# Every second transfer of the FF1 and FF2 weights issued from ScalarE's queue in place of SyncE's

## The chip, the cores and the metric

The kernel runs on all 8 cores of one Trainium2 chip. The metric is the device time of the slowest core in microseconds, the median of several runs. Core 2i + half computes 128 of the 512 tokens (block i) and one half of the output columns; no core talks to another.

## The reference

One transformer block in float32 with 512 tokens, width 2048 and feed-forward width 8192:

```python
mod = silu(c) @ w_ada + b_ada                     # shift1, scale1, gate1, shift2, scale2, gate2
h = modulate(rms_norm(x, g_mix), shift1, scale1)
proj = h @ w_in                                   # q, k, v, f_logit, u_g, v_g
attn = forgetting_attention(q, k, v, f_logit + b_f)
sgu = chunked_spatial_gating(gelu(u_g), gelu(v_g), g_sgu, w_s, b_s)
x = x + gate1 * (concatenate([attn, sgu]) @ w_out)
h2 = modulate(rms_norm(x, g_ffn), shift2, scale2)
x = x + gate2 * (square(relu(h2 @ w_ff1)) @ w_ff2)   # FF1, then FF2
```

## The kernel before

All weights come from HBM as one stream of units of 128x2048 float32 (1 MiB each) in the order of the list PLAN, into a ring of 8 slots (`raw`). PLAN has 240 places; FF1 has 64 units from place 140 on, FF2 32 units behind it, with four units of gate2 among them. SyncE issues every transfer: place p goes out when place p-4 (p-3 for the last 16) has landed and the unit that had the slot before is used up. ScalarE rounds each unit in two halves into `w_hi` (four halves deep), VectorE makes the remainder `w_lo`, and TensorE does three matmuls for each 128x128 block (high by high, high by low, low by high) into one PSUM bank. Every engine walks PLAN in order; between two units ScalarE also does the work that its list puts there: behind the last OUT unit the second norm and `h2`, in FF1 the relu and the rounding of `ff`. Units of `ada` kind are consumed by VectorE alone.

Of the kernel before, what the change touches and what calls it, by code (L numbers as in the profile page):

```python
# [55 lines left out]
def transfers():  # L56

    plan = []

    def ada_pair(g):  # L60
        return [("ada", m, t) for t in (2 * g, 2 * g + 1) for m in ("shift1", "scale1")]

    late = [("ada", m, t) for m in ("gate1", "shift2", "scale2") for t in range(KC)]
    plan.extend(ada_pair(0))
    for g in range(KC // 2):
        following = ada_pair(g + 1) if g + 1 < KC // 2 else late[0:4]
        plan.append(following[0])
        plan.append(("w", "KV", g))
        plan.extend(following[1:])
    at = 4  # L70
    for name, each in (("Q0", (0, 3, 0, 1)), ("Q1", (0, 1, 1, 1)), ("K1", (4, 4, 4, 4)), ("V1", (4, 4, 4, 4)),
                       ("VG0", (0, 1, 0, 1)), ("VG1", (0, 0, 1, 0)), ("U0", (0, 1, 0, 0)), ("U1", (1, 0, 0, 0)),
                       ("OUT", (0,) + (0,) * 15)):
        for u, more in enumerate(each):
            plan.append(("w", name, u))
            plan.extend(late[at:at + more])
            at += more
    assert at == len(late)

    plan.extend(("ada", "gate2", t) for t in range(KU))  # L80
    for u in range(KQ * DFF // N):
        plan.append(("w", "FF1", u))
    for u in range(2 * FFK // KU):
        plan.append(("w", "FF2", u))
        if u in GATES_BEHIND:
            plan.append(("ada", "gate2", KU + GATES_BEHIND.index(u)))
    return plan
# [13 lines left out]
def place(plan):  # L101

    free, slots = [0] * RING, []
    landed = used = 0

    def take():
        slot = free.index(min(free))
        at = max(landed, free[slot] + 1) + 1
        free[slot] = 10 ** 6
        return slot, at  # L110

    for unit in plan:
        if unit[1] == "KV" and unit[2] % 2:
            used = max(used, landed + 1) + NB
            slots.append(slots[kept])
            free[slots[kept][0]] = free[slots[kept][1]] = used
            continue
        slot, landed = take()
        if unit[1] == "KV":
            kept = len(slots)  # L120
            other, landed = take()
            used = max(used, landed + 1) + NB
            slots.append((slot, other))
            continue
        if unit[0] == "ada":
            free[slot] = landed + 1
        else:
            used = max(used, landed + 1) + (NB if unit[1] in ("K1", "V1") else 1)
            free[slot] = used
        slots.append((slot, slot))  # L130
    return slots
# [7 lines left out]
PLAN = transfers()  # L139
UNITS = stored_units(PLAN)  # L140
STORED = {unit: n for n, unit in enumerate(UNITS)}
SLOT = place(PLAN)
BRINGS = [not (unit[1] == "KV" and unit[2] % 2) for unit in PLAN]


def loads(p, hf=0):

    return sum(BRINGS[n] for n in range(p + 1) if SLOT[p][hf] in SLOT[n])
# [11 lines left out]
def halves_done(name, u):  # L160

    return 2 * (W_OF[name, u] + 1)
# [8 lines left out]
def window(p):  # L171

    return 4 if p < len(PLAN) - 16 else 3


def occupant(p, hf):

    before = [n for n in range(p) if SLOT[p][hf] in SLOT[n]]
    return PLAN[before[-1]] if before else None


def ada_done(m, t):

    return ADA_OF[m, t]


def block_program(nc, stream, c_in, x_in, x_own, vecs_in, w_f, b_f, span_in, w_s_t, b_s, out):
    with ExitStack() as ctx:
# [3 lines left out]
        def over(*tensors):  # L192

            early = ExitStack()
            made = [sb(name, shape, dt, early) for name, shape, dt in tensors]
            early.close()
            return made

        def sem(name):
            return ctx.enter_context(nc.semaphore(name))  # L200
# [43 lines left out]
        raw, = over(("raw", [P, RING, KU, N], F32))  # L244
# [20 lines left out]

        c_one, = over(("c_one", [1, D], F32))
        _, x_mixed = over(("under_mixed", [P, D - HALF], F32), ("x_mixed", [P, HALF], I32))
        span, = over(("span", [P, S], F32))
        vg, vn, zt = over(("vg", [P, N], F32), ("vn", [P, N], F32), ("zt", [P, 2, N], F32))
# [23 lines left out]
        raw_in = [sem(f"raw_in{i}") for i in range(RING)]  # L293
# [4 lines left out]
        half_used = sem("half_used")  # L298
        kv_summed = sem("kv_summed")
        ada_summed = sem("ada_summed")  # L300
# [104 lines left out]
        @block.sync  # L405
        def _(sp):

            for b in range(NB):
                sp.dma_start(x_tok[:, b, :], x_in[b]).then_inc(x_loaded[b], 16)  # L409
            for p, unit in enumerate(PLAN):  # L410
                if not BRINGS[p]:
                    continue
                if p >= window(p):

                    before = p - window(p)
                    for hf in range(2):
                        sp.wait_ge(raw_in[SLOT[before][hf]], 16 * loads(before, hf))
                for hf, name in enumerate(("K0", "V0") if unit[1] == "KV" else unit[1:2]):
                    old = occupant(p, hf)
                    if old is not None:  # L420

                        if old[0] == "w":
                            sp.wait_ge(half_used, halves_done(*old[1:]))
                        else:
                            sp.wait_ge(ada_summed, ada_done(*old[1:]))
                    src = stream[STORED["w", name, unit[2] // 2] if unit[1] == "KV" else STORED[unit]]
                    sp.dma_start(raw[:, SLOT[p][hf], :, :], src).then_inc(raw_in[SLOT[p][hf]], 16)
                if p == 1:
                    sp.dma_start(vecs[:, :], vecs_in).then_inc(vecs_loaded, 16)
                if p == RING - 1:  # L430

                    sp.wait_ge(c_spread, 4)
                    sp.dma_start(wf_raw[:, :, :], w_f).then_inc(small_loaded, 16)
                    sp.dma_start(bf_col[:, :], b_f).then_inc(small_loaded, 16)
                    sp.dma_start(span[0:H, :], span_in[0:H, :]).then_inc(small_loaded, 16)
                    sp.dma_start(span[64:65, :], span_in[H:H + 1, :]).then_inc(small_loaded, 16)
            for n in range(2):
                first, end = Y_PARTS[n][0]
                if n == 0:
                    sp.wait_ge(raw_in[SLOT[-1][0]], 16 * loads(len(PLAN) - 1))  # L440
                sp.wait_ge(y_ready, n + 1)
                sp.dma_start(out[:, N * n + first:N * n + end], y[:, n, first:end]).then_inc(y_stored, 16)
            sp.wait_ge(y_stored, 48)
# [37 lines left out]

        @block.scalar
        def _(act):
            def round_unit(s, name, u):
                w = W_OF[name, u]
                for hf in range(2):
                    half = 2 * w + hf
                    part = 2 * (u % 2) if name == "KV" else 2 * hf
                    act.wait_ge(raw_in[SLOT[s][hf]], 16 * loads(s, hf))
                    if half >= HALVES:  # L490

                        act.wait_ge(half_used, half + 1 - HALVES)
                    act.activation(w_hi[:, half % HALVES, :, :], raw[:, SLOT[s][hf], part:part + 2, :],  # L493
                                   ACT.Copy).then_inc(w_rounded, 1)
# [212 lines left out]
            for s, unit in enumerate(PLAN):  # L707
# [5 lines left out]
                if name == "FF2" and u in FINE:  # L713
                    round_chunks(s, u)
                else:
                    round_unit(s, name, u)
# [925 lines left out]
```

## Time and profile before

| | |
|---|---|
| median of 3 runs | 777.74 us (776.87 to 780.29) |
| the profiled execution's own time | 780.07 us |
| its span on the slowest core | 778.2 us (cores: 770.1 to 778.2 us) |
| busy PE / DVE / ACT | 673.0 / 645.2 / 442.6 us |
| DMA queue q1 (SyncE's) | 256.41 MB, 96.9% of 16 engines' span |
| HBM read | 257.06 MB, 331 GB/s over the span |
| chain that ended last | DMA raw<-in_stream 68%, PE 19%, DVE 10% |

Times are microseconds from the first instruction of the core. PE is TensorE, PEld its weight loads, DVE VectorE, ACT ScalarE, SP SyncE; a "q" behind a name (SPq) is the engine as an issuer of DMAs. The chain follows the work that ended last back to what released each step. Shares are averages over stages with different limits, so a stage is read by its own stretch of time. L423 and L425 are the two waits for a slot's former occupant in SyncE's program, L493 the rounding of half a unit on ScalarE.

### The profile page before, as it was taken

What the parts mean: (1) busy time and instruction counts of PE and PEld (TensorE: products, weight loads), DVE (VectorE), ACT (ScalarE), POOL (GpSimd) and SP (SyncE); (2) the same over time, 40 slices, a digit from 0 to 9 for tenths busy, and PEclk for the clock granted to TensorE, in tenths of its full rate; (3) what the DMA queues carried; (4) which work ended last, traced back from release to release, by engine and by line L of the source; (5) the groups of instructions that cost most, each with busy time, mean ns of one, the idle gap of its engine ahead of it and who ended that gap; (6) DMA issues with size and microseconds to landing.
All of it is one profiled execution on the core that took longest, in us unless ns stands there. A gap on an engine that the chain in (4) does not pass through costs nothing.

```text
span 778.2 us, 7962 instructions; the slowest of 8 cores (770.1 to 778.2 us)
## 1 busy us (share of the span) xinstructions
PE 673.0 (86%) x2808; PEld 528.2 (68%) x2808; DVE 645.2 (83%) x670; ACT 442.6 (57%) x615; POOL 32.7 (4%) x35
## 2 busy tenths in 40 slices
PE   4368786788699799879999987999999999888897
PEld 2256575565576588656878766888888877666675
DVE  1868979878998888777998688899999878888877
ACT  5722234247722343256866668788888777564665
POOL 1000000000000000010000000011011111000000
PEclk9779899899999999977888887999999999999999
DMA  8999999999999999999999899999999999999995
GB/s 266 342 332 338 342 346 346 333 341 349 339 339 339 344 345 335 341 329 333 343 336 342 288 317 317 313 342 341 344 336 336 344 344 347 328 347 339 344 344 193
DMA packets 36221, 258.10 MB, mean 332 GB/s; under 512 B 4043, under 2 KB 4555, under 8 KB 4949
## 3 DMA queue, kind: packets, MB, share of 16 engines
q1 hardware_dynamic: 35746, 256.41, 96.9%
q10 hardware_dynamic: 436, 1.19, 0.5%
q8 instruction: 22, 0.36, 0.2%
q14 instruction: 17, 0.14, 0.1%
HBM read 257.06 MB, written 0.52 MB: 331 GB/s over the span
## 4 chain that ended last, share of the span: by engine, by line
DMA 68%; PE 19%; DVE 10%; issue 1%; ACT 1%; SPq 0%; DVEq 0%; ACTq 0%
DMA raw<-in_stream 68%; PE bank L1201 6%; PE bank L1202 6%; PE bank L1203 6%; DVE w_lo L848 4%; DVE raw L863 4%; PE bank L1413 1%; ACT w_hi L493 0%; SPq L409 0%; DVE h_lo L903 0%; DVE diag L926 0%; DVE vn L1002 0%; PE bank L1231 0%; PE bank L1224 0%; PE bank L1232 0%
## 5 line engine op out<-in xcount | busy, mean ns | idle before, releaser
L848 DVE TENSOR_TENSOR w_lo<-raw,w_hi 128x1024 fp32r<-128x1024 f32 x290 | 352.3, 1250 | 80.2 <-ACT w_hi L493 76.6
L493 ACT ACTIVATE w_hi<-raw 128x1024 fp32r<-128x1024 f32 x290 | 297.8, 1054 | 164.6 <-DMA raw<-in_stream 118.8
L1201 PE MATMUL bank<-w_hi,h_hi 128*128 128x512 f32 x608 | 255.8, 421 | 74.3 <-DVE w_lo L848 63.6
L1202 PE MATMUL bank<-w_hi,h_lo 128*128 128x512 f32 x608 | 248.8, 409 | 0.0
L1203 PE MATMUL bank<-w_lo,h_hi 128*128 128x512 f32 x608 | 247.9, 408 | 0.0
L863 DVE SCALAR_TENSOR_TENSOR raw<-raw,c_row 128x2048 f32<-128x2048 f32 x88 | 200.8, 2297 | 20.3 <-DMA raw<-in_stream 20.2
L1201 PEld LDWEIGHTS bank<-w_hi,h_hi 128*128 128x128 f32 x608 | 121.1, 199 | 114.0 <-DVE w_lo L848 67.6
L1203 PEld LDWEIGHTS bank<-w_lo,h_hi 128*128 128x128 f32 x608 | 121.6, 200 | 27.0
L1202 PEld LDWEIGHTS bank<-w_hi,h_lo 128*128 128x128 f32 x608 | 121.6, 200 | 23.5
L512 ACT ACTIVATE xhat<-xhat,mod,a 128x512 f32<-128x512 f32 x16 | 12.2, 808 | 77.2 <-DVE a L896 77.2
L1201 PE MATMUL bank<-w_hi,ff_hi 128*128 128x512 f32 x100 | 41.8, 418 | 12.6 <-DVE w_lo L848 12.6
L1203 PE MATMUL bank<-w_lo,ff_hi 128*128 128x512 f32 x100 | 40.2, 402 | 0.0
L1202 PE MATMUL bank<-w_hi,ff_lo 128*128 128x512 f32 x100 | 40.2, 402 | 0.0
L479 POOL TENSOR_TENSOR relu<-relu 128x512 f32<-128x512 f32 x16 | 27.0, 1688 | 300.6 <-ACT relu L674 300.6
L1201 PEld LDWEIGHTS bank<-w_hi,ff_hi 128*128 128x128 f32 x100 | 19.4, 194 | 21.3 <-issue 15.7
L1203 PEld LDWEIGHTS bank<-w_lo,ff_hi 128*128 128x128 f32 x100 | 19.5, 195 | 4.3
L1202 PEld LDWEIGHTS bank<-w_hi,ff_lo 128*128 128x128 f32 x100 | 19.4, 194 | 3.8 <-issue 0.2
L855 DVE TENSOR_TENSOR w_lo<-raw,w_hi 128x512 fp32r<-128x512 f32 x28 | 17.5, 687 | 3.9 <-ACT w_hi L505 3.9
L505 ACT ACTIVATE w_hi<-raw 128x512 fp32r<-128x512 f32 x28 | 15.4, 620 | 6.4 <-DMA raw<-in_stream 6.4
L587 ACT ACTIVATE prob<-bank,neg_max 128x512 f32<-128x512 f32 x8 | 5.5, 688 | 23.0 <-DVE neg_max L972 23.0
L475 POOL TENSOR_TENSOR ws<-ws,mask 128x1024 f32<-128x1024 f32 x1 | 2.7, 2695 | 338.5 <-DMA ws<-in_w_s_t 338.5
L597 ACT ACTIVATE prob_t<-bank 128x512 f32<-128x512 f32 x8 | 4.8, 600 | 20.0 <-PE bank L1360 20.0
(164 smaller groups left out, 549.1 us busy)
## 6 DMA issues: line engine op xcount, KB each, us to landing
raw<-in_stream SPq DMA_DIRECT2D x240, 1024.0 KB, 12.1
x_tok<-in_x SPq DMA_DIRECT2D x4, 1024.0 KB, 11.9
ws<-in_w_s_t ACTq DMA_DIRECT2D x1, 512.0 KB, 9.8
x<-in_x_own ACTq DMA_DIRECT2D x1, 512.0 KB, 14.4
out<-y SPq DMA_DIRECT2D x1, 256.0 KB, 2.1
out<-y SPq DMA_DIRECT2D x1, 128.0 KB, 1.8
out<-y ACTq DMA_DIRECT2D x1, 128.0 KB, 1.8
vecs<-in_vecs SPq DMA_DIRECT2D x1, 65.0 KB, 20.2
```

The lines of the kernel that those rows point to most:

```text
L479: pool.tensor_tensor(relu[:, n % 2, :], relu[:, n % 2, :], relu[:, n % 2, :], ALU.mult).then_inc(relu_squared, 1)
L493: act.activation(w_hi[:, half % HALVES, :, :], raw[:, SLOT[s][hf], part:part + 2, :], ACT.Copy).then_inc(w_rounded, 1)
L505: act.activation(w_hi[:, half % HALVES, kk % 2, :], raw[:, SLOT[s][0], kk, :], ACT.Copy).then_inc(chunk_rounded, 1)
L512: act.activation(xhat[:, :, k, :], xhat[:, :, k, :], ACT.Identity, bias=mod[:, k:k + 1], scale=a1[:, k:k + 1]).then_inc(h_full, 1)
L587: act.activation(prob[:, hd % 2, :], bank[6][:, :], ACT.Exp, bias=neg_max[:, hd:hd + 1], accum_out=row_sum[:, hd:hd + 1]).then_inc(exps, 1)
L848: dve.tensor_tensor(w_lo[:, SLOT[s][hf], part:part + 2, :], raw[:, SLOT[s][hf], part:part + 2, :], w_hi[:, half % HALVES, :, :].bitcast(F3 ...
L855: dve.tensor_tensor(w_lo[:, SLOT[s][0], kk, :], raw[:, SLOT[s][0], kk, :], w_hi[:, (first + kk // 2) % HALVES, kk % 2, :].bitcast(F32), AL ...
L863: dve.scalar_tensor_tensor(out=w, in0=w, scalar=1.0, in1=c_row[:, :], op0=ALU.mult, op1=ALU.mult, accum_out=ada_sum[:, at:at + 1]).then_in ...
L1201: pe.matmul(dst, lhsT=hi, rhs=wh, start=start, stop=False)
L1202: pe.matmul(dst, lhsT=lo, rhs=wh, start=False, stop=False)
L1203: return pe.matmul(dst, lhsT=hi, rhs=wl, start=False, stop=stop)
L1413: pe.matmul(bank[6 + j % 2][:, :], lhsT=ones[:, :], rhs=diag[:, at:at + HH, :].rearrange("p k n -> p (k n)"), start=True, stop=True).then_ ...
```

## The change

A function says which places ScalarE issues: odd p whose place p-4 is a unit of FF1 or FF2, the last ten places excepted. SyncE skips those. ScalarE issues place s+4 in its rounding of unit s, right behind its wait for the landing of unit s and ahead of its wait for a free half of `w_hi`. The wait for the slot's former occupant is kept. The semaphores, slots, sources and sizes stay as they are.

```diff
+def issued_by_act(p):
+
+    return p % 2 == 1 and 4 <= p < len(PLAN) - 10 and PLAN[p - 4][1] in ("FF1", "FF2")
...
         def _(sp):
...
             for p, unit in enumerate(PLAN):
-                if not BRINGS[p]:
+                if not BRINGS[p] or issued_by_act(p):
                     continue
...
         def _(act):
+            def fetch(p):
+
+                old, slot = occupant(p, 0), SLOT[p][0]
+                if old[0] == "w":
+                    act.wait_ge(half_used, halves_done(*old[1:]))
+                else:
+                    act.wait_ge(ada_summed, ada_done(*old[1:]))
+                act.dma_start(raw[:, slot, :, :], stream[STORED[PLAN[p]]]).then_inc(raw_in[slot], 16)
+
             def round_unit(s, name, u):
                 w = W_OF[name, u]
                 for hf in range(2):
                     half = 2 * w + hf
                     part = 2 * (u % 2) if name == "KV" else 2 * hf
                     act.wait_ge(raw_in[SLOT[s][hf]], 16 * loads(s, hf))
+                    if hf == 0 and issued_by_act(s + 4):
+                        fetch(s + 4)
                     if half >= HALVES:
 
                         act.wait_ge(half_used, half + 1 - HALVES)
```

## Rows read from the trace of the kernel before

**Rows 1.** Stretches: us; busy PE, PEld, DVE, ACT, POOL; clock; DMA share; GB/s

```profile
460.00:470.00 10.00, 6.70 (x29) 5.74 (x29) 8.36 (x12) 2.95 (x9) 0.00 (x0) 0.72 1.02 334
470.00:480.00 10.00, 6.33 (x28) 5.40 (x28) 8.17 (x11) 9.88 (x21) 0.00 (x0) 0.71 1.00 347
480.00:490.00 10.00, 9.62 (x36) 7.59 (x36) 9.10 (x8) 7.45 (x8) 0.00 (x0) 0.80 0.83 285
490.00:500.00 10.00, 10.00 (x43) 8.27 (x42) 8.25 (x8) 7.50 (x8) 1.60 (x1) 0.89 0.96 302
...
520.00:610.00 90.00, 90.00 (x413) 74.46 (x412) 84.64 (x72) 73.74 (x79) 11.74 (x8) 1.00 1.00 340
610.00:770.00 160.00, 145.71 (x614) 113.41 (x613) 130.58 (x128) 103.74 (x121) 11.03 (x6) 0.98 0.99 339
```

**Rows 2.** Waits of SyncE's queue, 430 to 778 us: total us, times, longest

```profile
SPq L423 <- PE bank L1203: 91.9, 32, 7.3
```

**Rows 3.** DMA issues of the page: KB each, median us to landing

```profile
raw<-in_stream SPq DMA_DIRECT2D x240, 1024.0 KB, 12.1
```

## The prediction

> Where the change acts, the stream of weights and TensorE take turns as the limit. From 520 to 610 us TensorE is never idle, and from 610 us on the stream sets the pace: the DMA engines are 0.99 busy at 339 GB/s and TensorE works 145.71 of 160 us [rows 1]. At 339 GB/s one transfer of 1 MiB takes about 3.1 us, so whatever the stream loses in FF1 comes back at the end in full.
>
> Before, SyncE issues place p once p-4 has landed and its slot is free, which it still does while ScalarE is held up; 32 of its waits ended on TensorE freeing a slot [rows 2]. The ring then lets the stream run 8 places ahead of TensorE. Now an odd place is issued only when ScalarE reaches place p-4 in its own program. With four halves of w_hi, ScalarE reaches p-4 when TensorE is half through p-6, so an odd place is issued some 2.5 places later when the ring is full. ScalarE also does the second norm and h2 around 460 to 480 us, while the stream runs at 334 and 347 GB/s [rows 1]. There, by my estimate, places u5 and u7 of FF1 come 8 to 12 us later, and the DMA engines go idle for some of it. The mean lead falls from 8 places to about 6.75: 1.25 places of 3.1 us are 3.9 us. The stream was already short of work for 2.1 us of 480 to 500 us (busy 0.83 and 0.96) [rows 1], and part of the loss may fall into that gap; I take 1 us off. Once ScalarE waits for the stream, four transfers are in flight as before, landing in about 12 us [rows 3], and a second queue brings no bandwidth where the engines are already 0.99 to 1.00 busy. Sum: 777.7 + 3.9 - 1.0 = 780.6 us.
>
> The strongest way to the other side: two queues overlap the ends of transfers, and 1.5% more bandwidth over the 290 us from 480 us on takes off 4.4 us, more than the loss of lead: about 776 us, or 773.5 us if no lead is lost.
>
> I predict 780.6 us, 8 times in 10 between 775.5 and 786. Faster by over 0.5%: 0.13; within 0.5%: 0.47; slower by over 0.5%: 0.40.

## The result and the profile after

The changed kernel took 782.46 us (median of 19 runs, 778.89 to 789.12) and the kernel before 778.24 us (median of 19 runs, 776.15 to 798.43). The ratio is 1.0061, with a 95% interval from 1.0039 to 1.0084: about 4.7 us slower. In some executions of either kernel the cores of a die run at a lower clock and some per cent longer, and all ratios and intervals here compare the other executions alone, so they need not be the quotient of two medians. The runs of the changed kernel also fall into two groups: 12 lie between 778.9 and 783.7 us (median 780.7), 7 between 786.2 and 789.1 us, while 18 of the 19 runs before lie between 776.2 and 781.4 us. So part of the 4.7 us comes from long executions, and why a third of them is long isn't shown. The two profiled executions hardly differ in length (780.52 us after, 780.07 us before), so the traces show how the work moved, and the size of the loss has to come from timed runs.

The page of the changed kernel, its DMA queues (packets, MB, share of 16 engines), the chain of work that ended last, two groups of instructions (busy us, mean ns, idle before) and the DMA issues. Lines behind the new code are 16 higher than before:

```profile
q1 hardware_dynamic: 29842, 213.42, 81.0%
q10 hardware_dynamic: 6340, 44.19, 16.6%
...
DMA 77%; DVE 12%; PE 7%; ACT 2%; issue 1%; SPq 0%; DVEq 0%; ACTq 0%
...
L509 ACT ACTIVATE w_hi<-raw 128x1024 fp32r<-128x1024 f32 x290 | 291.7, 1051 | 168.9 <-DMA raw<-in_stream 130.4
L1217 PE MATMUL bank<-w_hi,h_hi 128*128 128x512 f32 x608 | 260.3, 428 | 68.8 <-DVE w_lo L864 60.6
...
raw<-in_stream SPq DMA_DIRECT2D x199, 1024.0 KB, 12.3
raw<-in_stream ACTq DMA_DIRECT2D x41, 1024.0 KB, 12.4
```

41 of 240 places moved to ScalarE's queue (q10). A transfer takes as long from issue to landing on either queue, 12.3 and 12.4 us, and nearly as long as before (12.1 us) [rows 3]. The chain that ended last is still mostly the stream: 77% now, 68% before.

The same stretches of core 7 as in [rows 1], from the changed kernel:

```profile
460.00:470.00 10.00, 5.78 (x34) 5.54 (x35) 9.93 (x10) 7.86 (x17) 0.00 (x0) 0.84 0.92 303
470.00:480.00 10.00, 9.36 (x35) 7.26 (x34) 8.13 (x8) 9.10 (x13) 0.00 (x0) 0.84 0.84 297
480.00:490.00 10.00, 10.00 (x46) 8.29 (x45) 9.11 (x8) 8.00 (x10) 1.60 (x1) 1.00 1.01 301
490.00:500.00 10.00, 10.00 (x48) 8.26 (x47) 9.36 (x10) 8.28 (x10) 1.14 (x1) 1.00 0.99 332
520.00:610.00 90.00, 87.00 (x376) 66.08 (x376) 77.33 (x66) 63.90 (x73) 7.95 (x8) 1.00 0.99 337
610.00:770.00 160.00, 146.70 (x613) 112.28 (x612) 132.95 (x129) 102.65 (x121) 6.80 (x6) 0.98 0.98 332
```

Two things moved. The DMA engines now run short at 460 to 480 us (0.92 and 0.84 busy, against 1.02 and 1.00), where they ran short a little later before. And between 520 and 610 us TensorE now stands idle for 3.0 us, where it was never idle. The granted clock of core 7 differs too: 0.81 from 420 to 460 us in the first trace and 1.00 from 420 to 450 us here, where TensorE's dip at the second norm begins before 460 us. So its two traces can't simply be subtracted. Over all eight cores, the packets of the trace sum to a median of 167.9 MB received by 500 us before and 167.15 MB after, and by 610 us to 205.35 and 204.45 MB: a lag of 0.9 MB, or 2.6 us at 340 GB/s. The last place lands 2.2 us later as a mean of the eight cores (768.9 us, before 766.7), and the cores end 2.7 us later (777.3 us, before 774.6): in this pair of traces the stream itself ends later.

SyncE's waits on core 7 from 430 to 778 us (total us, times, longest), which answer [rows 2]:

```profile
SPq L428 <- DMA raw<-in_stream: 248.9, 51, 7.2
SPq L428 <- PE bank L1219: 31.6, 6, 6.4
```

A slot that TensorE had yet to free ended 6 of its waits, 32 before. But this is no effect of the change alone. SyncE now issues fewer places, and the 32 belong to an execution in which TensorE of cores 6 and 7 was granted a clock of 0.81 from 420 to 460 us; the other six cores had 1 to 10 such waits before (core 1: 8) and 4 to 6 after (core 1: 4). Core 1 before, then after:

```profile
SPq L423 <- PE bank L1203: 21.6, 8, 4.0
```

```profile
SPq L428 <- PE bank L1219: 22.5, 4, 6.4
```

So on six of the eight cores the ring was hardly ever full before the change. For the odd places 153 to 201, all in FF1, the trace has both the time at which TensorE freed the slot and the time at which place p-4 landed. Before, the slot came last for 0 or 1 of these 25 places on cores 0 to 5, and for 10 and 8 of them on cores 6 and 7. After the change ScalarE issued each of them on every core within 0.02 us (median) of the landing of p-4: there it isn't late at all.

ScalarE's own timeline shows what two queues did to the order of arrival. Core 1 of the changed kernel (start us, us, engine, line, instruction, idle time before it and what ended it):

```profile
528.03 0.33 ACTq L496 DMA_DIRECT2D raw<-in_stream  x1
528.41 2.01 ACT L509 ACTIVATE w_hi<-raw 128x1024 fp32r<-128x1024 f32 x2 [2.10 <-DMA raw<-in_stream]
...
530.80 2.00 ACT L509 ACTIVATE w_hi<-raw 128x1024 fp32r<-128x1024 f32 x2
...
534.35 0.34 ACTq L496 DMA_DIRECT2D raw<-in_stream  x1
534.73 3.90 ACT L509 ACTIVATE w_hi<-raw 128x1024 fp32r<-128x1024 f32 x4 [1.44 <-DMA raw<-in_stream]
540.11 0.33 ACTq L496 DMA_DIRECT2D raw<-in_stream  x1
```

Core 1 of the kernel before:

```profile
534.92 1.06 ACT L493 ACTIVATE w_hi<-raw 128x1024 fp32r<-128x1024 f32 x1 [0.30 <-PE bank L1203]
536.28 1.07 ACT L493 ACTIVATE w_hi<-raw 128x1024 fp32r<-128x1024 f32 x1 [0.30 <-PE bank L1203]
537.64 1.06 ACT L493 ACTIVATE w_hi<-raw 128x1024 fp32r<-128x1024 f32 x1 [0.29 <-PE bank L1203]
```

In these lines of the kernel before, ScalarE rounds a half every 1.36 us and waits only for TensorE. After, it waits for a landing, then rounds two units (four halves) with at most a short piece of its other FF1 work between them, then mostly waits again. The trace's landing records say why; these are places 157 to 163 on core 1, issued and landed in us:

```
place      157    158    159    160    161    162    163
before
 issued   501.3  504.0  506.7  509.6  512.9  516.1  519.3
 landed   512.9  516.0  519.2  522.5  525.2  528.3  531.5
after
 issued   503.8  503.2  509.8  509.2  515.9  515.2  521.8
 landed   515.9  515.1  521.8  521.0  528.0  527.4  534.3
```

Units came singly, 3.1 us apart. Now two come together every 6 us or so, and the odd one, which is wanted first, comes even after the next even one. The Trainium skill, "DMA: Bandwidth & Descriptors", section "Queues, rings and completion order", says that each of the DMA engines takes turns between the queues it has work for, packet by packet. The trace agrees: two transfers that are in flight on the two queues side by side land within 0.6 to 0.8 us of each other in this table. And each landing lets the next transfer of its own queue go out, four places on, so a pair that lands together is followed by a pair that is issued together.

### The profile page after: what moved, and what is told of

Same layout as the page of the kernel before. It is cut to its first block, busy times and chain, and to the rows that moved or that the text cites. A ratio compares the mean times of both kernels' runs of the same rounds, so it can differ in the third digit from the quotient of the medians.

```text
span 778.7 us, 7921 instructions; the slowest of 8 cores (774.4 to 778.7 us)
## 1 busy us (share of the span) xinstructions
PE 677.2 (87%) x2808; PEld 523.3 (67%) x2808; DVE 642.8 (83%) x670; ACT 436.3 (56%) x615; POOL 24.9 (3%) x35
## 4 chain that ended last, share of the span: by engine, by line
DMA 77%; DVE 12%; PE 7%; ACT 2%; issue 1%; SPq 0%; DVEq 0%; ACTq 0%
DMA raw<-in_stream 77%; DVE w_lo L864 7%; DVE raw L879 3%; PE bank L1217 2%; PE bank L1219 2%; PE bank L1218 2%; ACT w_hi L509 1%; PE bank L1429 0%; DVE x_hat L1052 0%; SPq L414 0%; DVE diag L942 0%; DVE vn L1018 0%; PE bank L1247 0%; DVE x L1054 0%; DVE zt L1027 0%
## 5 line engine op out<-in xcount | busy, mean ns | idle before, releaser
L509 ACT ACTIVATE w_hi<-raw 128x1024 fp32r<-128x1024 f32 x290 | 291.7, 1051 | 168.9 <-DMA raw<-in_stream 130.4
L1217 PE MATMUL bank<-w_hi,h_hi 128*128 128x512 f32 x608 | 260.3, 428 | 68.8 <-DVE w_lo L864 60.6
L1219 PE MATMUL bank<-w_lo,h_hi 128*128 128x512 f32 x608 | 250.7, 412 | 0.0
L1217 PEld LDWEIGHTS bank<-w_hi,h_hi 128*128 128x128 f32 x608 | 123.0, 202 | 115.4 <-DVE w_lo L864 68.3
L1218 PEld LDWEIGHTS bank<-w_hi,h_lo 128*128 128x128 f32 x608 | 123.4, 203 | 22.9
L484 POOL TENSOR_TENSOR relu<-relu 128x512 f32<-128x512 f32 x16 | 19.5, 1216 | 307.9 <-ACT relu L690 307.9
L1475 PE MATMUL bank<-ident,x_tok 128*128 128x128 f32 x64 | 9.3, 311 | 6.1 <-DVE x_tok L900 5.7
## 6 DMA issues: line engine op xcount, KB each, us to landing
raw<-in_stream SPq DMA_DIRECT2D x199, 1024.0 KB, 12.3
raw<-in_stream ACTq DMA_DIRECT2D x41, 1024.0 KB, 12.4
```

What stands on the lines that cost most here:

```text
L484: pool.tensor_tensor(relu[:, n % 2, :], relu[:, n % 2, :], relu[:, n % 2, :], ALU.mult).then_inc(relu_squared, 1)
L1217: pe.matmul(dst, lhsT=hi, rhs=wh, start=start, stop=False)
L1218: pe.matmul(dst, lhsT=lo, rhs=wh, start=False, stop=False)
L1219: return pe.matmul(dst, lhsT=hi, rhs=wl, start=False, stop=stop)
L1475: ins = pe.transpose(bank[4 * (b % 2) + j][:, P * (k - KU * j):P * (k - KU * j + 1)], x_tok[:, b, P * k:P * (k + 1)], ident[:, :])
```

## The experiments

Nine runs on three chips, three to a chip, each compared with the kernel before on its own chip (781.59, 778.65 and 790.99 us). Medians of different chips aren't compared. Six of them change only which places ScalarE issues; the whole change is the odd places 145 to 229, with some left out behind units of gate2.

### The two places at the second norm alone

```diff
-    return p % 2 == 1 and 4 <= p < len(PLAN) - 10 and PLAN[p - 4][1] in ("FF1", "FF2")
+    return p in (145, 147)
```

> ScalarE issues only places 145 and 147 (u5 and u7 of FF1), the two that came 6.5 and 2.9 us later on core 1 of the changed kernel (470.0 and 472.5 us against 463.5 and 469.6 us); SyncE issues all others. Theory A (the stream goes idle at the second norm, once, and never makes it good): most of the loss, ratio 1.003 to 1.006, and by 500 us each core has received about 1 MB less than before, as in the changed kernel (median of the cores 167.1 against 168.2 MB there on undisturbed ones). Theory B (the loss comes from odd places issued late or in pairs through all of FF1 and FF2): ratio 0.999 to 1.001. Theory C (a second queue costs bandwidth): the same as B.

782.57 us (12 runs) against 781.59 us: ratio 1.0009, from 0.9990 to 1.0027. The stream does run short at the second norm, most of all on core 3, 460 to 480 us (busy PE, PEld, DVE, ACT, POOL; clock; DMA share; GB/s):

```profile
460.00:480.00 20.00, 12.89 (x53) 10.56 (x52) 16.37 (x22) 13.80 (x30) 0.00 (x0) 0.71 0.78 261
```

The DMA engines of this core are idle for a fifth of this stretch; the mean of the eight cores is a busy share of 0.92, a loss of 1.6 us. Theory A (this gap, never made good, is most of the loss) falls, but the interval reaches to 2.1 us, so the gap can still be a part of it.

### All but those two

```diff
+    return p % 2 == 1 and 149 <= p < len(PLAN) - 10 and PLAN[p - 4][1] in ("FF1", "FF2")
```

> ScalarE issues the odd places from 149 on (u9 of FF1), so all of the change but the two issues at the second norm. Theory A: ratio 0.999 to 1.002, landings in pairs all the same, and 168 MB received by 500 us on undisturbed cores. Theory B: ratio 1.004 to 1.007. Theory C: ratio above 1.004 and fewer GB/s between 520 and 650 us than the 340 to 345 of before.

784.76 us (8 runs) against 781.59 us: ratio 1.0054, from 1.0026 to 1.0082. Core 2:

```profile
460.00:480.00 20.00, 15.78 (x64) 13.64 (x65) 17.90 (x20) 16.27 (x30) 0.00 (x0) 0.75 1.00 340
740.00:750.00 10.00, 10.00 (x46) 8.29 (x45) 9.17 (x9) 8.07 (x8) 0.00 (x0) 1.00 0.92 261
```

No gap at the second norm, and a loss as large as that of the whole change on its own chips (the whole wasn't run on this one). Between 500 and 650 us the eight cores still receive 334 to 343 GB/s, so theory C, that a second queue costs bandwidth, has no support. A new gap stands at 740 us, right where the ScalarE issues end and the window is three places.

### The same hold on one queue

```diff
                         sp.wait_ge(raw_in[SLOT[before][hf]], 16 * loads(before, hf))
+                if p % 2 == 1 and 4 <= p < len(PLAN) - 10 and PLAN[p - 4][1] in ("FF1", "FF2"):
+                    sp.wait_ge(w_rounded, 2 * W_OF[PLAN[p - 4][1:]] + 1)
```

> One queue as before, but SyncE issues each of the same odd places only after ScalarE has rounded the first half of place p-4; the even places behind it wait with it, since the queue is in order. If what costs is that the issue waits for ScalarE (theories A and B), the ratio is that of the changed kernel or a little above, 1.005 to 1.010, with single landings about 3 us apart in place of pairs. If the second queue is the cost (theory C), the ratio is 0.999 to 1.002.

786.96 us (6 runs) against 781.59 us: ratio 1.0080, from 1.0055 to 1.0105. Core 3:

```profile
460.00:480.00 20.00, 12.73 (x50) 11.12 (x51) 16.79 (x21) 15.65 (x31) 0.00 (x0) 0.74 0.66 228
480.00:500.00 20.00, 20.00 (x91) 16.54 (x91) 17.93 (x16) 15.37 (x17) 1.59 (x1) 1.00 1.00 317
```

Landings come about 3 us apart (core 3: 522.7, 525.8, 528.7, 531.9 us), so no second queue and no pairs are needed to lose time by holding the stream back. But this hold is heavier, as the even places wait too. By 500 us the cores have a median of 164.9 MB, against 166.4 MB with places 145 and 147 moved alone. The 1.5 MB between the two are 4.4 us at 340 GB/s, and are still there at 690 us (229.35 and 230.95 MB). The two kernels lie 4.9 us apart on the same chip (786.96 us, and 782.08 us as the median of the others without its one execution of 796.80 us). That fits a loss that is paid about in full; but the hold goes on through FF1 and FF2, so that the early part alone costs this isn't shown.

### The kernel before on the second chip

> The kernel before, unchanged, for a trace from the chip of the other runs. If the wait at the second norm costs what its idle DMA engines show (theory A), the kernel before has the DMA engines 0.99 to 1.00 busy from 460 to 480 us on most cores, against 0.77 to 0.99 with places 145 and 147 moved alone, and its slowest cores lose nothing elsewhere. If its slowest cores are already short in 480 to 500 us (0.90 busy, as cores 6 and 7 of the first trace), the loss of the two places falls partly into time that is lost anyway, which would explain the measured ratio of 1.0009 for them. From 740 to 750 us its engines are 0.99 busy at 337 GB/s or more.

One look, 777.36 us. Cores 3 and 0:

```profile
460.00:480.00 20.00, 16.47 (x69) 14.09 (x68) 18.04 (x19) 17.10 (x29) 0.00 (x0) 0.78 1.00 333
```

```profile
740.00:750.00 10.00, 9.20 (x40) 6.79 (x39) 7.10 (x7) 6.05 (x8) 0.00 (x0) 1.00 1.00 338
```

Neither gap is there without the change. Its cores aren't short in 480 to 500 us either (0.99 to 1.01 busy), so that time "lost anyway" there doesn't explain why the gap at the second norm costs so little.

### FF1 alone, and FF2 alone

```diff
+    return p % 2 == 1 and 149 <= p < 205
```

> ScalarE issues the odd places 149 to 203 only (all in FF1), SyncE the rest. Theory D (the loss of the change sits at the end of the ScalarE issues: places that land in pairs meet the window of three places and the DMA engines run short around 740 us, 260 to 307 GB/s on cores 2 and 4 of the changed kernel and of the one with places from 149 on): ratio 0.999 to 1.002, since the pairs come apart long before the window narrows, and 335 GB/s or more from 740 to 750 us on all cores. Theory B (odd places late and in pairs through all of FF1, with two streams at a time, cost as they go): ratio 1.003 to 1.006.

778.91 us (12 runs) against 778.65 us: ratio 1.0007, from 0.9991 to 1.0023. As a cost paid as it goes, theory B falls for FF1: 28 of the 41 moved issues cost 0.5 us, at most 1.8.

```diff
+    return p % 2 == 1 and 205 <= p < len(PLAN) - 10 and PLAN[p - 4][1] in ("FF1", "FF2")
```

> ScalarE issues the odd places 205 to 229 only (all in FF2), SyncE the rest. Theory D: ratio 1.003 to 1.006 and 260 to 310 GB/s in 730 to 750 us on several cores. Theory B: ratio 1.000 to 1.002, as only 11 of the 41 moved issues are left.

780.42 us (12 runs) against 778.65 us: ratio 1.0014, from 0.9999 to 1.0029. The gap at 740 us is there on core 0, and not on core 1 of the run with FF1 alone:

```profile
740.00:750.00 10.00, 10.00 (x46) 8.29 (x45) 8.84 (x9) 7.97 (x8) 0.00 (x0) 1.00 0.85 253
```

```profile
740.00:750.00 10.00, 10.00 (x46) 8.29 (x45) 8.39 (x8) 7.32 (x7) 0.00 (x0) 1.00 0.99 337
```

The place is that of theory D, but the size is below its range and the interval contains 1. A finer measure is the mean of the eight cores' times in the same timed runs, which the slowest core doesn't decide: with FF2 alone it rose by 1.5 us (774.8 to 776.3 us), with the odd places 149 to 203 alone by 0.4 us (to 775.2 us), and with the two places at the second norm alone, on the chip before, by 0.5 us (777.4 to 777.9). So FF2 is the largest part, and a real one. By their ratios the three parts apart cost less than together, on two chips without the whole beside them, so the next step was to take parts away from the whole.

### The whole again, and the whole without a part, on one chip

> The changed kernel itself, as the measure for the two runs beside it on the same chip: ratio 1.003 to 1.008, the DMA engines 0.88 to 0.92 busy from 460 to 480 us on most cores and 275 to 310 GB/s from 740 to 750 us on several.

794.73 us (8 runs, of which the ratio uses 3) against 790.99 us: ratio 1.0054, from 1.0034 to 1.0074.

```diff
+    return p % 2 == 1 and 145 <= p < 205
```

> ScalarE issues the odd places 145 to 203 (second norm and FF1), SyncE all of FF2. If the loss is made in FF2 near the end, ratio 1.000 to 1.002. If it is made at the second norm and only has to exceed the slack, ratio 1.003 to 1.006, close to the whole. The engines should be 0.88 to 0.92 busy from 460 to 480 us either way.

790.77 us (12 runs): ratio 1.0002, from 0.9991 to 1.0013.

```diff
+    return p in (145, 147) or p % 2 == 1 and 205 <= p < len(PLAN) - 10 and PLAN[p - 4][1] in ("FF1", "FF2")
```

> ScalarE issues places 145 and 147 and the odd places 205 to 229, SyncE the rest. If the two idle stretches (second norm, and 730 to 750 us) make the loss and the 28 issues of the middle of FF1 do nothing, ratio equal to the whole within 0.2%. If the middle's pairs and late odd places cost as they go, ratio 1.001 to 1.003, clearly below the whole.

795.05 us (7 runs, of which the ratio uses 4): ratio 1.0046, from 1.0028 to 1.0063.

This settles where the loss is made on this chip. Without the FF2 part it is gone; without the middle of FF1 it is all there. The mean of the eight cores says the same: it rose by 0.7 us without the FF2 part (783.3 to 784.0 us) and by 4.6 us with it (to 787.9). Core 6, one of the slowest, without the FF2 part:

```profile
460.00:480.00 20.00, 13.42 (x59) 11.31 (x60) 16.97 (x21) 16.22 (x31) 0.00 (x0) 0.82 0.81 279
650.00:690.00 40.00, 40.00 (x161) 33.26 (x160) 33.29 (x28) 28.94 (x31) 4.79 (x3) 0.82 0.99 327
690.00:765.00 75.00, 72.58 (x288) 57.88 (x287) 64.92 (x63) 47.85 (x52) 0.00 (x0) 0.89 1.00 341
```

and with it, without the middle:

```profile
460.00:480.00 20.00, 14.28 (x59) 12.37 (x60) 17.46 (x20) 16.34 (x31) 0.00 (x0) 0.73 0.87 292
650.00:690.00 40.00, 40.00 (x160) 33.26 (x159) 33.29 (x28) 28.90 (x31) 4.79 (x3) 0.81 0.85 290
690.00:765.00 75.00, 68.19 (x276) 53.49 (x275) 64.38 (x63) 46.39 (x49) 0.00 (x0) 0.93 0.99 333
```

On this chip TensorE's granted clock was lower (0.81 from 500 to 690 us on this core in both runs) and TensorE had no idle time up to 690 us in either. From 690 to 765 us it was idle 2.4 us in the first and 6.8 us in the second; on the other cores of that die, 2.5, 1.5 and 1.5 us against 5.9, 4.5 and 5.7 us. The mean difference, 3.7 us, is close to the measured one: 3.9 us between the medians of the runs that the ratios use (794.69 and 790.77 us).

Who waited for what, core 6 from 700 to 750 us (total us, times, longest), without the FF2 part:

```profile
ACT w_hi L509 <- PE bank L1219: 12.3, 17, 3.6
ACT w_hi L509 <- DMA raw<-in_stream: 5.9, 6, 1.6
...
PE bank L1217 <- DVE w_lo L864: 1.6, 2, 0.9
```

and with it:

```profile
ACT w_hi L509 <- DMA raw<-in_stream: 17.1, 8, 3.9
ACT w_hi L509 <- PE bank L1219: 4.3, 5, 2.9
...
PE bank L1217 <- DVE w_lo L864: 6.4, 6, 2.1
```

ScalarE goes from waiting mostly for TensorE to waiting mostly for landings, in few and long waits, and TensorE waits behind it. On this chip it isn't mainly a matter of bytes: by 690 us the four cores of this die had 227.9, 228.5, 227.8 and 228.9 MB without the FF2 part, and 228.0, 228.7, 227.4 and 228.1 MB with it, a mean of 0.2 MB less, or 0.7 us, and the last place lands 1.1 us later (778.3 against 777.2 us), while the cores end 3.4 us later (790.0 against 786.6 us). It is when each place is whole (core 6, in us):

```
place          222    223    224    225    226    227    228    229    230    231
without FF2
 issued       714.0  716.9  722.8  726.5  729.7  732.6  735.3  738.1  741.6  744.5
 landed       726.5  729.6  732.5  735.2  738.1  741.5  744.4  748.1  750.5  753.2
with FF2
 issued       715.6  720.1  723.7  723.7  730.7  730.7  737.4  737.4  743.1  748.3
 landed       729.1  730.6  735.1  737.4  742.4  743.0  748.3  749.1  751.0  755.2
```

Place 226 comes 4.3 us later and 228 3.9 us later, while 227 and 229 come 1.5 and 1.0 us later and 230 0.5 us: the first of each pair is late by about as much as one unit takes.

The issue times show where these last pairs come from. SyncE's window narrows to three places from place 224 on, but ScalarE still issues place p on the landing of p-4. So SyncE's 226 and ScalarE's 227 both go out on the landing of 223, and likewise 224 with 225 and 228 with 229. In the traces of the changed kernel on both chips, and of the kernel without the middle, all eight cores issue each of these three pairs 0.0 us apart, where the kernel before has 2.3 to 3.6 us between them. In 720 to 730 us 3.6 to 3.9 transfers are in flight in the traces after the change and without the middle (cores 0, 2, 4 and 6), against 2.9 to 3.0 before. A kernel in which ScalarE's window narrows too wasn't tried.

The chip also explains why lateness in FF1 costs so little here. With SyncE issuing the middle of FF1, all of the odd places 153 to 201 went out 0.07 us (median) after TensorE had freed the slot, on all eight cores: TensorE sets the pace and the ring is full. With ScalarE issuing them, they went out 3.6 us after that. A unit then landed 10.5 us before TensorE was ready for it in place of 15.0 us (means of eight cores), which is still early enough.

## Why the prediction was near in size and wrong in cause

The prediction said 780.6 us from 777.7 us, a loss of 2.9 us, with 775.5 to 786 as its range. Measured were 782.46 us and a ratio of 1.0061, about 4.7 us. The time and the direction fit; the main step does not, so that the number came out near is in good part luck.

**Main cause.** The loss is made by the ScalarE issues in FF2, from about 650 us on. On one chip that was tested by taking parts away. With SyncE issuing all of FF2 again and everything else as changed, the kernel took 790.77 us against 790.99 us before (ratio 1.0002, from 0.9991 to 1.0013), while the whole change beside it cost 1.0054 (1.0034 to 1.0074). With the middle of FF1 given back to SyncE instead, the cost stayed, 1.0046 (1.0028 to 1.0063). How the issues cost time is read from the traces. Places are whole in pairs, 5 to 6 us apart, in place of one every 3 us, and the first of a pair comes up to 4.3 us late. From place 224 on the change itself makes these pairs: SyncE waits for the landing three places back and ScalarE for the one four places back, so both issue on the same landing. TensorE stands idle for 5.7 us from 690 to 765 us as a mean of four cores, against 2.0 us without the FF2 issues.

**What failed: the term of 3.9 us for lost lead.** A place p is asked for once place p-4 has landed and its slot of the ring is free. The prediction took it that the ring of 8 slots is full, that each odd place then goes out 2.5 places later, and that the mean lead of 8 places falls by 1.25, which "comes back at the end in full". In place of 3.9 us, the two early parts cost 1.0009 and 1.0007 when each was moved alone, some 1.2 us together on two chips. Neither the full ring nor the delay held. The ring was full on few cores: before the change TensorE freed the slot after place p-4 had landed for 0 or 1 of the 25 odd places 153 to 201 on six cores, for 10 and 8 on the two at a lower clock, and the 32 waits for a slot were read from one of these two (six of the other seven had 1 to 10). After the change those odd places went out within 0.02 us of the landing of p-4, so not late. On another chip, where TensorE's clock in FF1 was 0.81 to 0.84 and the ring was full, ScalarE issued them 3.6 us after the slot was free, about 1.1 places of 3.3 us instead of 2.5; and there the same kernel, with these issues and those at the second norm but none in FF2, lost nothing (1.0002). The sum had 2.5 wrong by its own working, too: a full ring lets SyncE issue place p when TensorE has finished p-8, and half through p-6 is 1.5 places later. The 1.0007 (0.9991 to 1.0023) of the odd places 149 to 203 of FF1 alone was measured where the stream sets the pace.

**The stretch at the second norm.** Its gap is real: with only places 145 and 147 (u5 and u7 of FF1) moved, the DMA engines were 0.92 busy from 460 to 480 us as a mean of eight cores and 0.78 on the worst, a loss of 1.6 us as a mean. But that kernel took 1.0009 of the time before (0.9990 to 1.0027), so the gap costs less than the 3.9 us, though up to 2.1 us isn't excluded. The 1 us taken off for time "already short" from 480 to 500 us rested on core 7; six of the eight cores were 0.99 to 1.01 busy there. Holding back the stream more on one queue, for the even places as well and through FF1 and FF2, did cost (1.0080): by 500 us it had 1.5 MB less than with the two places moved, and took 4.9 us longer. So a lost lead can have a price.

**Half right: the second queue.** It brought no bandwidth and took next to none: between 500 and 650 us the eight cores received 338 to 342 GB/s after the change and 340 to 341 before. The Trainium skill says in "DMA: Bandwidth & Descriptors", section "Issuing engines are not separate DMA queues", that transfers started by different engines run on the same DMA engines and interleave. The shares of the two queues agree: 51.1% and 48.3% of the DMA engines' time from 520 to 560 us on one core. The prediction stopped at bandwidth. "Four transfers are in flight as before" was true in FF1, with 12.3 and 12.4 us from issue to landing, and missed two things: they no longer end one by one in the order in which they are used, and in the last 16 places, where three were in flight before, there are now up to four.

**Right in kind, too large: late issue at the second norm.** In the profiles the odd place u5 of FF1 was issued at 470.0 us in place of 463.5 us on core 1, and u7 at 472.5 in place of 469.6 us, 6.5 and 2.9 us later; the prediction's estimate was 8 to 12 us.

**The strongest way to the other side** was 1.5% more bandwidth from overlapped ends (776 us, or 773.5 us, which should be 773.3, without lost lead). Nothing of it showed.

**What stays open.** The parts were not taken away on the chip of the first result. There the two traces differ in another way: the stream is 0.75 MB (2.2 us) behind by 500 us and its last place lands 2.2 us late, so a share of the early gap in that loss isn't excluded. FF2 alone cost only 1.0014 (0.9999 to 1.0029), or 1.5 us as a mean of the eight cores, on another chip with a higher clock than the one where its removal gave back the whole loss. Why it costs less there isn't shown. In FF2 three things act together: the pairs, ScalarE being behind when it takes over (DMA share 0.85 to 0.90 from 650 to 690 us on all eight cores, with ScalarE issuing at the second norm and in FF2 only), and the window of three places from place 224 on, where the stream fell to 253 to 283 GB/s from 740 to 750 us on some cores. A kernel with one width of window for both issuers wasn't tried, so their shares are argued, not shown.

## What to carry to other kernels

Two queues with equal transfers in flight didn't deliver faster here; on most cores they delivered two at a time, and whoever uses the buffers in order gets the first of the two late. Before splitting a stream, look at when each buffer is whole, not only at GB/s, and give both issuers the same rule for how far they run ahead. Take the moved part away from the whole as well as trying it alone: with the early part alone the kernel took 1.0002 of the time before, and with the late part added 1.0054. And look at more than the slowest core before a term rests on it: its 32 waits for a slot were 1 to 10 on six of the other seven.

## What was unexpected of the hardware

The pairing locks in by itself. In FF1, in the whole change, an odd place and the even one behind it landed 0.2 to 1.3 us apart (median by core) although ScalarE and SyncE issue them on their own and the first two were issued 2.9 to 6.5 us off their time. With the places from 149 on moved alone, two cores had landings 3 us apart, and five had the odd place paired with the even one ahead of it, 0.2 to 1.6 us apart. So the phase seems to depend on how the stretch begins.

The chips differed more than the kernels: the kernel before took 778.65 us on one and 790.99 us on another. On the second of these the cores of the kernels read had a mean granted TensorE clock of 0.85 to 0.90, and TensorE of core 6 was busy for all of 500 to 690 us, however the stream was issued.
